# A fourth of the gathered v rows summed by TensorE with diagonal fp32 matmuls, and one semaphore per ring buffer

**Profile.** One profiled execution on the slowest core, in us unless ns is written; L12 is line 12 of the kernel. 1 busy time (PEld: TensorE's weight loads), 2 busy tenths in 40 slices (PEclk: granted clock), 3 DMA queues, 4 the chain that ended last, 5 costly groups with the idle time before them and its releaser, 6 DMA issues.

```text
span 4096.3 us, 25989 instructions
## 1 busy us (share of the span) xinstructions
PE 1265.9 (31%) x6625; PEld 1066.3 (26%) x6625; DVE 3255.3 (79%) x3401; ACT 415.2 (10%) x511; POOL 997.3 (24%) x1172
## 2 busy tenths in 40 slices
PE   7999999999998000000000000000000000000000
PEld 6777887889987000000000000000000000000000
DVE  3344987332368999999899999999999999999998
ACT  3344223121231000000000000000000000000000
POOL 0000000000000433333343333334333333433332
PEclk9999999999999555555555555555555555555555
DMA  3221332324321999988999998899998889999998
GB/s 135 83 72 62 95 99 82 103 92 154 92 83 51 395 422 422 381 361 348 374 395 422 422 376 361 334 364 421 422 422 353 360 350 374 422 422 422 422 422 339
DMA packets 260746, 1201.39 MB, mean 293 GB/s; under 512 B 18480, under 2 KB 127328, under 8 KB 127840
## 3 DMA queue, kind: packets, MB, share of 16 engines
q0 software_dynamic: 147456, 1073.81, 63.9%
q1 hardware_dynamic: 112720, 122.86, 9.3%
q10 hardware_dynamic: 528, 4.19, 0.3%
HBM read 1196.59 MB, written 4.19 MB: 293 GB/s over the span
## 4 chain that ended last, share of the span: by engine, by line
DVE 37%; PE 30%; DMA 20%; issue 10%; DVEq 2%; ACT 1%; SPq 0%; POOLq 0%; ACTq 0%; POOL 0%
DVE PS L1222 28%; PE PS L638 24%; DMA ring<-in_peer_u,idxs 19%; PE PS L787 4%; DVE ring L1231 4%; DVEq L1222 1%; PE PS L622 0%; DVE B L1151 0%; DVE B L1148 0%; DVE B L1153 0%; PE PS L704 0%; ACT G L442 0%; PE PS L810 0%; DVE B L1134 0%; DVEq L1228 0%
## 5 line engine op out<-in xcount | busy, mean ns | idle before, releaser
L1222 DVE SCALAR_TENSOR_TENSOR PS<-ring,hact,PS 128x2048 f32<-128x2048 f32 x512 | 1205.8, 2355 | 84.4 <-DVE B L1155 12.7
L1231 DVE SCALAR_TENSOR_TENSOR ring<-ring,PS 128x2048 f32<-128x2048 f32 x512 | 1160.4, 2286 | 70.8 <-DMA ring<-in_peer_u,idxs 70.0
L367 POOL DMA_INDIRECT ring<-in_peer_v,idxs x512 | 480.9, 939 | 978.2 <-DVE PS L1222 926.8
L367 POOL DMA_INDIRECT ring<-in_peer_u,idxs x512 | 481.0, 940 | 769.0 <-DVE ring L1231 709.4
L871 DVE TENSOR_TENSOR Wl<-raw,Wh 128x2048 fp32r<-128x2048 f32 x106 | 242.7, 2290 | 331.1 <-ACT Wh L397 328.4
L638 PE MATMUL PS<-aTh,Wh 128*128 128x512 f32 x1184 | 464.3, 392 | 2.3 <-ACT B L449 0.9
L638 PE MATMUL PS<-aTl,Wh 128*128 128x512 f32 x1184 | 460.9, 389 | 0.0
L638 PE MATMUL PS<-aTh,Wl 128*128 128x512 f32 x1184 | 460.8, 389 | 0.0
L359 POOL COPY idxs<-B 128x8 uint32 x128 | 26.9, 210 | 996.0 <-DVEq L848 995.1
L397 ACT ACTIVATE Wh<-raw 128x2048 fp32r<-128x2048 f32 x105 | 201.3, 1917 | 552.4 <-PE PS L638 411.9
L638 PEld LDWEIGHTS PS<-aTh,Wh 128*128 128x128 f32 x1184 | 222.2, 188 | 51.9 <-issue 4.5
(11 more groups left out here) (175 smaller groups left out, 1373.9 us busy)
## 6 DMA issues: line engine op xcount, KB each, us to landing
raw<-in_w_in SPq DMA_DIRECT2D x58, 1024.0 KB, 5.1
raw<-in_w_out SPq DMA_DIRECT2D x16, 1024.0 KB, 5.4
raw<-in_peer_w_q SPq DMA_DIRECT2D x16, 1024.0 KB, 5.3
raw<-in_w_attn_out SPq DMA_DIRECT2D x8, 1024.0 KB, 5.3
raw<-in_w_conv_out SPq DMA_DIRECT2D x8, 1024.0 KB, 5.4
ring<-in_peer_u,idxs POOLq DMA_INDIRECT x512, 16.7
ring<-in_peer_v,idxs POOLq DMA_INDIRECT x512, 8.0
XH<-in_x SPq DMA_DIRECT2D x4, 1024.0 KB, 7.9
```

The lines of the kernel that those rows point to most:

```text
L367: pool.indirect_dma_start(ring[:, s, :], None, table[0], bass.IndirectOffsetOnAxis(idxs[:, h * RING + s:h * RING + s + 1], 0),).then_inc(g ...
L1222: v.scalar_tensor_tensor(out=y_ps, in0=ring[:, s, :], scalar=hact[:, bass.ds(r * tiles + n, 1)], in1=y_ps, op0=ALU.mult, op1=ALU.add).then ...
L1231: v.scalar_tensor_tensor(out=ring[:, s, :], in0=ring[:, s, :], scalar=1.0, in1=xn_ps, op0=ALU.mult, op1=ALU.mult, accum_out=hid[:, bass.ds ...
```

**Old kernel.**

| what | value |
|---|---|
| time, median of 3 runs | 4100.55 us (4100.12 to 4100.84) |
| span of the profiled execution | 4096.3 us |
| VectorE busy | 3255.3 us, 79% of the span |
| TensorE busy | 1265.9 us, 31%, none of it in the expert stage |
| GpSimd busy | 997.3 us, 24% |
| DMA | 1201.39 MB, mean 293 GB/s |
| granted TensorE clock in the expert stage | 0.50 of full speed |
| one v tile on VectorE | 2355 ns, x512 |
| one u tile on VectorE | 2286 ns, x512 |

**Task.**

```python
def peer_ffn(xn, w_q, sub_keys, u_tab, v_tab):
    ...  # queries, scores, two rounds of top-k: idx and gates, 128 per token
    def block(args):                       # 128 tokens
        xt, it, gt = args
        hid = jnp.einsum("tkd,td->tk", u_tab[it], xt)
        act = jax.nn.gelu(hid) * gt
        return jnp.einsum("tk,tkd->td", act, v_tab[it])
    y = lax.map(block, (xb, ib, gb))       # 4 blocks
...
    h = h + peer_ffn(rmsnorm(h, norm_ffn_g[l]), ...)
return rmsnorm(h, final_norm_g)
```

**Patch.** Of each four tiles of v rows, the fourth (tiles 3, 7, 11, ...; ring buffers 3 and 7) is no longer added by VectorE. ScalarE builds a 128x128 diagonal matrix of the tile's column of `hact` (four such matrices in rotation), and TensorE multiplies it in fp32 with the tile as four matmuls of 512 columns, which accumulate over the block's 32 tiles in PSUM banks 4 to 7. VectorE's own sum moves to banks 0 to 3, where the normalised tokens lie during the u tiles; so these are written to PSUM (`xn_to_psum`) after the block's sums have been read, and no longer ahead of its v tiles. The residual takes two additions in place of one. The counter `tile_used` becomes one semaphore for each of the 8 ring buffers.

```diff
--- before.py
+++ after.py
@@ -57,6 +57,9 @@
 MASKED = -3.0e38
 UK, UC = 8, 256
 RING = 8
+ROUNDS = HK // RING
+VP = 4
+DG = 4
 RANK_STEPS = 5 * TB + 2
 HEAD_STEPS = 14
 CONV_AT = (0, 12, 24, 36, 46, 54, 2 * TAPS)
@@ -208,7 +211,9 @@
 
         PS = ctx.enter_context(nc.psum_tensor("PS", [P, 8, T], F32))
         xn_ps = PS[:, 0:4, :].rearrange("p b t -> p (b t)")
-        y_ps = PS[:, 4:8, :].rearrange("p b t -> p (b t)")
+        y_ps = PS[:, 0:4, :].rearrange("p b t -> p (b t)")
+        y_pe = PS[:, 4:8, :].rearrange("p b t -> p (b t)")
+        diag = G[:, 2048:2048 + DG * P].rearrange("p (s t) -> p s t", s=DG)
 
 
         w_loaded = [sem("w_loaded0"), sem("w_loaded1")]
@@ -234,7 +239,8 @@
             sem(n) for n in ("rank_step", "head_step", "gate_step", "sub_ready", "gexp_done", "idx_ready"))
         staged = sem("staged")
         gathered = [sem(f"gathered{s}") for s in range(RING)]
-        tile_used = sem("tile_used")
+        slot_used = [sem(f"slot_used{s}") for s in range(RING)]
+        diag_built = sem("diag_built")
         y_cleared = sem("y_cleared")
         xn_in_psum, gelu_done, hact_ready = sem("xn_in_psum"), sem("gelu_done"), sem("hact_ready")
         y_added, fin_sq, fin_ms, fin_std, fin_step, out_ready, stored = (
@@ -362,7 +368,7 @@
                             pool.wait_ge(staged, m * (4 * rounds) + r * 2 + (part * 2 * rounds + h + 1))
                             for s in range(RING):
 
-                                pool.wait_ge(tile_used, m * 2 * HK + r * 2 * RING + (part * HK + h * RING + s + 1))
+                                pool.wait_ge(slot_used[s], m * (4 * rounds) + r * 2 + (part * 2 * rounds + h + 1))
                                 pool.nop(nofuse=True)
                                 pool.indirect_dma_start(
                                     ring[:, s, :], None, table[0],
@@ -589,9 +595,17 @@
             def experts(m, last):
                 act.wait_ge(y_cleared, m + 1)
                 act.activation(hact[:, :], hid[:, :], ACT.Gelu_apprx_tanh).then_inc(gelu_done, 1)
+                act.wait_ge(hact_ready, m + 1)
+                for j in range(HK // VP):
+                    n = VP * j + VP - 1
+                    if j >= DG:
+                        before = n - VP * DG
+                        act.wait_ge(slot_used[before % RING], m * (2 * ROUNDS) + (ROUNDS + before // RING + 2))
+                    act.activation(diag[:, j % DG, :], ident[:, :], ACT.Copy, scale=hact[:, n:n + 1])\
+                       .then_inc(diag_built, 1)
                 if not last:
                     gate_exp(m + 1)
-                act.wait_ge(y_added, m + 1)
+                act.wait_ge(y_added, m * 2 + 2)
                 act.activation(squares, XH[:, bass.ds(m, 1), :].rearrange("p a n -> p (a n)"), ACT.Square,
                                accum_out=stat[:, 0:1]).then_inc(fin_sq, 1)
                 act.wait_ge(fin_ms, m + 1)
@@ -829,6 +843,21 @@
             with pe.Fori(1, 4) as it:
                 peer_q(it, False)
             scores(3, 1)
+
+
+            def expert_rows(m):
+                for j in range(HK // VP):
+                    n = VP * j + VP - 1
+                    s = n % RING
+                    pe.wait_ge(gathered[s], m * (32 * (HK // RING)) + 16 * (HK // RING + 1 + n // RING))
+                    pe.wait_ge(diag_built, m * (HK // VP) + (j + 1))
+                    for b in range(4):
+                        ins = pe.matmul(PS[:, 4 + b, :], diag[:, j % DG, :], ring[:, s, b * T:(b + 1) * T],
+                                        start=j == 0, stop=j == HK // VP - 1)
+                    ins.then_inc(slot_used[s], 1)
+
+            with pe.Fori(0, TB) as m:
+                expert_rows(m)
 
 
         @block.vector
@@ -1205,7 +1234,8 @@
                 for j in (2 * h, 2 * h + 1):
                     ranked = rank(3, j, range(1), ranked)
                 choose(0, PH - 2 + h)
-            v.sem_inc(tile_used, RING)
+            for s in range(RING):
+                v.sem_inc(slot_used[s], 1)
 
 
 
@@ -1217,10 +1247,13 @@
             def add_v(m, r, tiles):
                 for n in range(tiles):
                     s = n % RING
-                    v.wait_ge(gathered[s], m * (32 * (HK // RING)) + r * (2 * tiles) + 16 * (HK // RING + 1 + n // RING))
-                    v.wait_ge(tile_used, m * 2 * HK + r * tiles + (RING + HK + n))
+                    if s % VP == VP - 1:
+                        continue
+                    before = n - 2 if s % VP == 0 else n - 1
+                    v.wait_ge(gathered[s], m * (32 * ROUNDS) + r * (2 * tiles) + 16 * (ROUNDS + 1 + n // RING))
+                    v.wait_ge(slot_used[before % RING], m * (2 * ROUNDS) + r * (tiles // RING) + (ROUNDS + 2 + before // RING))
                     v.scalar_tensor_tensor(out=y_ps, in0=ring[:, s, :], scalar=hact[:, bass.ds(r * tiles + n, 1)],
-                                           in1=y_ps, op0=ALU.mult, op1=ALU.add).then_inc(tile_used, 1)
+                                           in1=y_ps, op0=ALU.mult, op1=ALU.add).then_inc(slot_used[s], 1)
 
             def experts(m, last):
                 v.wait_ge(xn_in_psum, m + 1)
@@ -1230,14 +1263,13 @@
                         v.wait_ge(gathered[s], m * (32 * (HK // RING)) + r * 16 + 16)
                         v.scalar_tensor_tensor(out=ring[:, s, :], in0=ring[:, s, :], scalar=1.0, in1=xn_ps,
                                                op0=ALU.mult, op1=ALU.mult,
-                                               accum_out=hid[:, bass.ds(r * RING + s, 1)]).then_inc(tile_used, 1)
-                v.wait_ge(tile_used, m * 2 * HK + (RING + HK))
+                                               accum_out=hid[:, bass.ds(r * RING + s, 1)]).then_inc(slot_used[s], 1)
+                for s in range(RING):
+                    v.wait_ge(slot_used[s], m * (2 * ROUNDS) + (ROUNDS + 1))
                 v.memset(y_ps, 0.0).then_inc(y_cleared, 1)
                 gate_norm(m)
                 v.wait_ge(gelu_done, m + 1)
                 v.tensor_tensor(hact[:, :], hact[:, :], gates[:, :], ALU.mult).then_inc(hact_ready, 1)
-                if not last:
-                    xn_to_psum(m + 1)
                 v.wait_ge(y_cleared, m + 1)
                 v.wait_ge(hact_ready, m + 1)
                 v.nop(nofuse=True)
@@ -1248,9 +1280,14 @@
                 if not last:
                     gate_shift(m + 1)
 
-                v.wait_ge(tile_used, m * 2 * HK + (RING + 2 * HK))
+                for s in range(RING):
+                    v.wait_ge(slot_used[s], m * (2 * ROUNDS) + (2 * ROUNDS + 1))
                 hm = XH[:, bass.ds(m, 1), :].rearrange("p a n -> p (a n)")
                 v.tensor_tensor(hm, y_ps, hm, ALU.add).then_inc(y_added, 1)
+                v.wait_ge(y_added, m * 2 + 1)
+                v.tensor_tensor(hm, y_pe, hm, ALU.add).then_inc(y_added, 1)
+                if not last:
+                    xn_to_psum(m + 1)
                 v.wait_ge(fin_sq, m + 1)
                 mean_square(stat[:, 0:1], stat[:, 1:2]).then_inc(fin_ms, 1)
                 v.wait_ge(fin_std, m + 1)
```

**Effect.** Change in run time: -4.2%.

The changed kernel takes 3928.32 us (median; 3928.12 to 3930.18), the kernel before 4100.69 us: a ratio of 0.9581, with a 95% interval of 0.9568 to 0.9595. 172 us are gone.

A forecast was written before the change was run, and what follows sets the result against it. The prediction took DMA to bound u tiles and VectorE the first three blocks' v tiles, with DMA bounding both after the change. Its terms, 4100 - 189 + 30 + 5, gave 3946 us; it said 3942, range 3903 to 3985.

The forecast's parts named there:

- Which engine was the limit: Expert stage: DMA limits u tiles at 418 to 420 GB/s, VectorE the first three blocks' v tiles, with DMA at 357.
- The floor: Expert stage: with DMA never idle, a block takes 256 x 2.49 = 637 us instead of 700, saving at most 189.
- What VectorE is left with: v tiles: moving 32 of 128 takes 81 us per block off VectorE, leaving about 290, below 318 us of gathers.
- The boundary between blocks: Between blocks: second addition of 2.3 us, token write of 2.4 us and last matmuls pause the DMA, costing 10 us per block.
- The end: Last block: its v tiles already run at 420 GB/s without choosing, so no gain, and 5 us are taken off.
- TensorE: v tiles: TensorE should keep up, at 5 to 7 us per tile against 9.9 us of gathers for four tiles.
- The way to a slower kernel: v tiles on TensorE take over 11.6 us each; at 12 us, about 4180 us total; chance of slower 0.03.
- The sum: Whole kernel: 4100 - 189 + 30 + 5 = 3946 us, with 3942 us given as the forecast.

**Why the prediction was right.**

The main cause of the 172 us: VectorE was the limit while the tiles of `peer_v` rows (v tiles, 1 MB each, 128 per block of tokens) were summed, and the change moved enough of them to TensorE that the gathers became the limit. In the first of the four blocks VectorE took 383 us from the clearing of its sum to the addition to the residual, and never waited for a gather, while the gathers of 128 v tiles need 318 us at 422 GB/s. With 32 tiles per block moved to TensorE this stretch takes 323 us, and the gathers run at 411 to 422 GB/s through the whole expert stage but for its end. A block takes 642.5 us in place of 700.0, in the mean of the first three. Four runs show it from both sides. With the choosing of experts for the next block taken out, which VectorE does among the v tiles, and all tiles left on VectorE, the old kernel took 3930.5 us, as good as the change. With the same taken out of the changed kernel, VectorE's wait for gathers rose from 109.5 to 290.5 us and the time fell by only 2 us, to 3926.0. With one v tile in eight on TensorE in place of one in four the time was 4001.2 us, and with one in two 3922.7: the gain grows with the tiles until the gathers' time is nearly reached, and then stops.

Point by point:

- **Which engine was the limit.** The prediction read the DMA as the limit of the u tiles (those of `peer_u` rows) and VectorE as the limit of the v tiles in three of the four blocks, from the rates of 418 and 357 GB/s. Right; the last block, already at 420 GB/s for want of choosing, gained 0.3 us up to the end of the kernel.
- **The floor.** It put a block without idle DMA at 256 x 2.49 = 637 us. Measured, 642.5. The 2.49 us do not quite follow from the 418 to 420 GB/s it was taken from, which give 2.50 to 2.51 us for 1.05 MB; but 2.49 us is the distance at which u tiles follow each other in the trace. In the Trainium skill, "DMA: Bandwidth & Descriptors", section "Where 436 GB/s comes from", the ports through which the DMA engines write on-chip memory are the ceiling, at 435 GB/s. The trace stays 3% below it: 422 GB/s is the highest that any of the 40 slices of either kernel shows. The same section lets transfers from HBM be bound at about 358 GB/s; here the gathers read HBM at 422, and the measurement decides.
- **What VectorE is left with.** It said 290 us per block. This was too low: 96 tiles and eight choosings of 7 us are some 301 us. The choosing was put at 48 us, which leaves out the one ahead of the first v tile, though gathers of v rows run beside it too. And the tiles were costed at one price of 2.52 us; in the old kernel they start 2.50 us apart, in the changed one three in four start 2.57 us after the one ahead, through the new semaphores. The run with the new semaphores alone, all tiles on VectorE, took 4131.8 us, 32 more than the old kernel. In the changed kernel both errors fell into the slack below 318 us and cost nothing, but little of it was left: VectorE waited only 12 to 14 us for gathers in each of the first three blocks. With one tile in eight on TensorE the semaphores did cost, as 99 us were gained and not 120.
- **The boundary between blocks.** It took off 10 us per block for the second addition, the write of the tokens to PSUM and the last matmuls. This step missed in size: the block is 5.5 us above its floor, and one store of 1 MB of output, some 2.5 us at the same rate, is part of that. VectorE starts its first u tile 18.7 us after its last v tile, and the gathers of 8 buffers last 8 x 2.49 = 20 us. The DMA fell to 355 and 396 GB/s for two stretches of 10 us, some 2.3 us of gathers lost.
- **The end.** It took off 5 us for the last block. Measured, nothing: from the clearing of the sum to the addition the block's v tiles took 320.7 us where they took 323.4, and these 2.7 us paid for the second addition of 2.3 us.
- **TensorE.** It estimated 5 to 7 us per tile at the low clock against 9.9 us for four gathers. Measured, 5.1 to 6.8. The figure was good and two readings under it were not. The granted clock did not stay at the 0.50 of the old kernel but was 0.76 in the mean over v tiles. And the 612 ns taken for one fp32 matmul of 512 columns are one instruction, where the trace shows 1024 of them for 128 tiles of four matmuls, two for each; they overlap, so that eight take 3.70 us at a granted clock of 0.99. The way to a slower kernel, over 11.6 us per tile, was far off: even with 64 tiles per block TensorE waited 1.3 us for the gather of each tile.
- **The sum.** The terms add up to 3946 us, and the forecast says 3942, four less without a term for them. Measured, 3928.3. Of the 18 us between the sum and the measurement, 13.5 are the 10 us per block that were 5.5, three times, and 5 are the end that cost nothing, less 3.3 us by which the expert stage began later, which no term had. The rest is that the medians differ by 172.4 us and the two profiled executions by 169.6.

What stays open: why VectorE's queue has a semaphore instruction of its own ahead of most tiles with the new semaphores and none with the old counter, though both wait twice per tile; and what delays the start of the expert stage. VectorE's first clearing came at 1660.0 us in the old kernel, at 1661.1 and 1661.9 in the two other runs that gave TensorE no tiles, and at 1662.5 to 1663.7 in the four that did.

**What to carry to other kernels.**

Compare the limits stage by stage: where one engine alternates with the DMA as the limit, what an offload can gain is the distance between the two in that stage, here 383 us of VectorE against 318 us of gathers, 65 us per block of which 57.5 were gained, and not the 81 us taken away. Once the gathers are saturated, more offload brings next to nothing. Look also at what shares the bottleneck engine: here the offload bought no more than taking the 56 us of choosing per block out of VectorE's way would have. What a pause at a boundary costs is not read from its length alone: VectorE's 18.7 us in the changed kernel cost some 2.3 us of gathers, and its 11 us in the old kernel some 7 us, where fewer gathers were under way. That the number under way is the cause is argued, not shown.

**What the runs showed of the hardware.**

- A tile of VectorE ahead of which its queue has a semaphore instruction starts 0.07 us later than one without (2.57 us after the tile ahead against 2.50). With one semaphore per ring buffer and all tiles on VectorE, 416 of 512 tiles had one, and the kernel was 32 us slower.
- The clock granted to TensorE followed its load: 0.50 while it had no work in the u tiles, 0.76 in the mean over v tiles with a tile of matmuls every 9.9 us, 0.99 with one every 5 us, the levels being 1.2 and 2.4 GHz. A tile fell from 5.8 us in the mean to 3.70 us, so that twice the tiles made TensorE busy for 230 us in a stretch of 307 us, against 168 in 296. In the Trainium skill, "TensorE: Matmul & The Clock Gate", section "What's actually happening", 1.2 GHz is the default state and activity is what releases the engine to 2.4 GHz; the rows agree: 0.50 without work, 0.99 with the densest.
- The fp32 matmuls with a diagonal read the same ring as VectorE and the landing gathers, and neither was slowed: a tile of VectorE takes 2355 ns with and without them, and the DMA moved 418 to 422 GB/s over the v tiles.
